# The group with the forget gate's columns first in block 2's mixer, and VectorE's half of a weight split one step later

### Which function is being tuned?

```python
def hybrid_mixer(xn, w_in, b_forget, ..., w_out, layer_idx):
    proj = xn @ w_in          # xn: rmsnorm(h, norm_mix)
    qa, ka, va, qb, kb, vb, fb, qc, kc, vc, gc = jnp.split(proj, ...)
    o = causal_block_attention(qa, ka, va, HEAD_DIM ** -0.5)
    ...
    log_f = jax.nn.log_sigmoid((fb + b_forget).astype(jnp.float32))
    cum = jnp.cumsum(log_f, axis=1).transpose(0, 2, 1)
    # logit[t, s] += cum[t] - cum[s]
    o_b = causal_block_attention(split_heads(qb, FOX_HEADS), split_heads(kb, FOX_HEADS),
                                 split_heads(vb, FOX_HEADS), FOX_DIM ** -0.5, cum)
    ...
    o_c = retention_chunkwise(qr, kr, split_heads(vc, RET_HEADS))
    ...
    return jnp.concatenate([o_a, o_b, o_c], axis=-1) @ w_out

def second_block(x, p, ...):
    h = x
    for i in range(DEPTH):    # 2 layers
        xn = rmsnorm(h, norm_mix[i])
        h = h + hybrid_mixer(xn, ...)
        ...                   # dense or expert MLP, then a gated projection
```

### Which lines change?

In both layers of block 2 `vf` is now the first group and `qkb` the second; the fine mode begins one group earlier, with `qkb`. The gate's work is spread over more steps on all three engines, and the wait for the norm's scale moves from `qkb`'s evacuation to `vf`'s. Separately, VectorE's lane is made with `late=True`: in fine mode, in both blocks, `take` only queues the two halves, and VectorE does the first at the end of the next tick and the second at the one after, where before it did the first within `take`. ScalarE and TensorE keep their lane's behaviour.

```diff
--- before.py
+++ after.py
@@ -76,29 +76,27 @@
 
 
 
-    def __init__(self, pieces, split):
-        self.pieces, self.split = pieces, split
+    def __init__(self, pieces, split, late=False):
+        self.pieces, self.split, self.late = pieces, split, late
         self.piece = self.cut = 0
-        self.side, self.flags, self.fine, self.second = [], set(), False, None
+        self.side, self.flags, self.fine, self.halves = [], set(), False, []
 
     def take(self, key):
         i = self.piece
         assert self.pieces[i][0] == key, (self.pieces[i][0], key)
-        self.rest()
+        self.rest(2)
         while self.cut < min(i + WR, len(self.pieces)):
-            self.split(self.cut, 0)
-            self.second = self.cut
-            if not self.fine:
-                self.rest()
+            self.halves += [(self.cut, 0), (self.cut, 1)]
+            self.rest(2 if not self.fine else 0 if self.late else 1)
             self.cut += 1
         self.piece += 1
         return i
 
-    def rest(self):
-
-        if self.second is not None:
-            self.split(self.second, 1)
-            self.second = None
+    def rest(self, n=1):
+
+
+        for _ in range(min(n, len(self.halves))):
+            self.split(*self.halves.pop(0))
 
     def tick(self):
         for g in list(self.side):
@@ -213,7 +211,7 @@
             up(("out1", l, n), dr["w_out"][l], n * 512, 512)
         mlp(("m1", l), None, dr["w_up"][l], dr["w_down"][l], 4096)
     for l in range(2):
-        for name, c0, n in (("qkb", 1536, 512), ("vf", 2048, 260), ("qa", 0, 512), ("ka", 512, 512), ("va", 1024, 512),
+        for name, c0, n in (("vf", 2048, 260), ("qkb", 1536, 512), ("qa", 0, 512), ("ka", 512, 512), ("va", 1024, 512),
                             ("qkc", 2308, 512), ("vgc", 2820, 512)):
             up(("in2", l, name), dr["w_in_2"][l], c0, n)
         for kp in range(2):
@@ -479,7 +477,7 @@
         tg, n2q = sig("tg", 2), sig("n2q", 1)
         par_a, par_v = sig("par_a", [("lame", 0), ("rth", 0)]), sig("par_v", [("lama", 0), ("lamd", 0), ("rtl", 0)])
         (lame, rth), (lama, lamd, rtl) = (par_a.part(x) for x in ("lame", "rth")), (par_v.part(x) for x in ("lama", "lamd", "rtl"))
-        e2 = sig("e2", 2, ("qkb", "vf", "qa", "ka", "va", "qkc", "vgc"), 2)
+        e2 = sig("e2", 2, ("vf", "qkb", "qa", "ka", "va", "qkc", "vgc"), 2)
         H2X = ("qb", "kb", "qa", "ka", "qkc")
         hx2, q2h, q2v, rot2 = sig("hx2", 2, H2X, 2), sig("q2h", 2, H2X), sig("q2v", 2, H2X[:-1]), sig("rot2", 2, 2)
         rcp2, dp2 = sig("rcp2", 2, 12), sig("dp2", 2, range(4, 12))
@@ -1024,7 +1022,8 @@
                 yield
 
             def fox_gate(l):
-                yield
+                for _ in range(3):
+                    yield
                 y = LF[:, 8:16]
                 pe.wait_ge(*lf.at(l))
                 bank(7)
@@ -1035,7 +1034,7 @@
                 yield
 
             def qkb_task(l):
-                for _ in range(4):
+                for _ in range(2):
                     yield
                 pe.wait_ge(*e2.at(l, "qkb", 1))
                 for name, src in (("qb", QB), ("kb", KB)):
@@ -1408,24 +1407,23 @@
 
 
             for l in range(2):
-                for kp, t in group(("in2", l, "qkb"), 512, banks=(2, 3)):
+                for kp, t in group(("in2", l, "vf"), 260):
                     if (kp, t) == (0, 0):
                         if l == 0:
                             half(("nm", 0), XN, 1, (tg.at(1), None))
                         else:
                             half(("nm", 1), X, 1, (xadd.at("pg", 0, 1, 1), None))
+                free[4], free[5] = lfe.at(l, 0), lfe.at(l, 1)
+                lane.side.append(fox_gate(l))
+                lane.tick()
+                lane.fine = True
+                for kp, t in group(("in2", l, "qkb"), 512, banks=(2, 3)):
                     if (kp, t) == (1, 0):
                         task = begin(qkb_task(l))
                 free[2], free[3] = e2.at(l, "qkb", 0), e2.at(l, "qkb", 1)
+                lane.side.append(attend2(l))
                 lane.side.insert(0, task)
                 lane.tick()
-                for kp, t in group(("in2", l, "vf"), 260):
-                    pass
-                free[4], free[5] = lfe.at(l, 0), lfe.at(l, 1)
-                lane.side.append(attend2(l))
-                lane.side.insert(0, fox_gate(l))
-                lane.tick()
-                lane.fine = True
                 for name in ("qa", "ka"):
                     b0 = 2 if name == "qa" else 4
                     for kp, t in group(("in2", l, name), 512, banks=(b0, b0 + 1)):
@@ -1773,7 +1771,10 @@
             def fox_gate(l):
                 for t in range(T):
                     act.wait_ge(*acc(("in2", l, "vf"), t))
+                    if t == 0:
+                        act.wait_ge(*(rsd.at("nm", 1) if l else rs0.at(0)))
                     act.mul(VB[:, t, :], PS[:, 4 + t, 0:256], rs[:, t:t + 1]).then_inc(*e2.inc(l, "vf", t))
+                yield
                 z = LF[:, 16:24]
                 act.wait_ge(*fe.at(l))
                 act.activation(z, z, ACT.Ln, bias=1.0).then_inc(*fl.inc(l))
@@ -1783,14 +1784,10 @@
             def qkb_task(l):
                 for t in range(T):
                     act.wait_ge(*acc(("in2", l, "qkb"), t))
-                    if t == 0:
-                        act.wait_ge(*(rsd.at("nm", 1) if l else rs0.at(0)))
                     act.mul(QB[:, t, :, 0:64], PS[:, 2 + t, 0:256].rearrange("p (h d) -> p h d", h=4), rs[:, t:t + 1])
                     act.mul(KB[:, t, :, 0:64], PS[:, 2 + t, 256:512].rearrange("p (h d) -> p h d", h=4),
                             rs[:, t:t + 1]).then_inc(*e2.inc(l, "qkb", t))
                     yield
-                yield
-                yield
                 for name, to in (("qb", QBT), ("kb", KBT)):
                     act.wait_ge(*hx2.at(l, name, 0))
                     act.copy(to[0:66, 0:2, :], PS[0:66, 6, :].rearrange("p (h m) -> p h m", h=2)).then_inc(*q2h.inc(l, name))
@@ -1958,23 +1955,22 @@
                     act.activation(H2, PS[:, 4, :], ACT.Silu).then_inc(*f_sil.inc(u))
 
             for l in range(2):
-                for i, kp, t in lane.up(("in2", l, "qkb")):
+                for i, kp, t in lane.up(("in2", l, "vf")):
                     if (kp, t) == (0, 0):
                         if l == 0:
                             two_norms()
                         else:
                             half(("nm", 1), 1, gain4(("nm", 1), 1))
                             norm(("nm", 1), xadd.at("pg", 0, 1, 1), None)
+                lane.side.append(fox_gate(l))
+                lane.tick()
+                lane.fine = True
+                for i, kp, t in lane.up(("in2", l, "qkb")):
                     if (kp, t) == (1, 0):
                         task = begin(qkb_task(l))
+                lane.side.append(attend2(l))
                 lane.side.insert(0, task)
                 lane.tick()
-                for _ in lane.up(("in2", l, "vf")):
-                    pass
-                lane.side.append(attend2(l))
-                lane.side.insert(0, fox_gate(l))
-                lane.tick()
-                lane.fine = True
                 for name, to in (("qa", QAT), ("ka", KAT)):
                     for i, kp, t in lane.up(("in2", l, name)):
                         if (kp, t) == (1, 0):
@@ -2083,7 +2079,7 @@
                 dve.wait_ge(*wh.at(i, h))
                 dve.tensor_tensor(WL[:, i % WR, c], slots[s][:, c], WH[:, i % WR, c].bitcast(F32), ALU.subtract).then_inc(*wl.inc(i, h))
 
-            lane = Lane(PIECES, split)
+            lane = Lane(PIECES, split, True)
 
             def half(key, h, gains, hi=XTH, lo=XTL, nch=4, b0=6):
                 for r in range(nch // 2):
@@ -2434,8 +2430,13 @@
                 dve.wait_ge(*fz.at(l))
                 dve.tensor_scalar(x, x, 0.0, None, ALU.min).then_inc(*own.inc())
                 dve.wait_ge(*own.now())
+                step = own.now()
+                yield
+                dve.wait_ge(*step)
                 dve.wait_ge(*fl.at(l))
                 dve.tensor_tensor(y, x, z, ALU.subtract).then_inc(*lf.inc(l))
+                yield
+                yield
                 dve.wait_ge(*fxc.at(l))
                 for t in range(T):
                     cu = PS[:, 7, 8 * t:8 * t + 4].unsqueeze(2)
```

### What did one profiled run look like?

The page is one execution under the profiler, slowest core; times in us unless marked ns, Lnnn a source line. Parts: engine busy times, 40 slices in busy tenths (PEclk is TensorE's granted clock), DMA queues, the critical chain, the costliest instruction groups (busy, mean ns, idle before and its releaser), DMA issues.

```text
span 2453.9 us, 29337 instructions
## 1 busy us (share of the span) xinstructions
PE 2405.1 (98%) x11568; PEld 1999.9 (81%) x11568; DVE 1757.4 (72%) x2125; ACT 1496.4 (61%) x1950; POOL 78.9 (3%) x103
## 2 busy tenths in 40 slices
PE   8999999999999999999999999999999999999998
PEld 6888888888888887778888777888888888888886
DVE  5655655566466556565555669999999999999997
ACT  5355544544555445554446558777878777777775
POOL 0000000000000000010000100000000000000000
PEclk9999999999999999999999999999999999999999
DMA  8453565544536554345555359999999999999992
GB/s 286 138 176 134 172 244 190 178 160 143 182 124 207 181 191 145 120 142 189 171 190 162 113 210 370 394 387 375 387 379 383 380 383 378 386 376 384 382 390 97
DMA packets 267947, 612.00 MB, mean 249 GB/s; under 512 B 12401, under 2 KB 17367, under 8 KB 267805
## 3 DMA queue, kind: packets, MB, share of 16 engines
q1 hardware_dynamic: 263324, 594.31, 68.3%
q0 software_dynamic: 4320, 15.49, 1.6%
q10 hardware_dynamic: 160, 0.27, 0.0%
HBM read 599.26 MB, written 11.01 MB: 249 GB/s over the span
## 4 chain that ended last, share of the span: by engine, by line
PE 90%; DVE 5%; ACT 3%; issue 1%; POOL 0%; DMA 0%; SPq 0%; ACTq 0%; DVEq 0%
PE PS L739 25%; PE PS L741 25%; PE PS L740 25%; DVE WL L2084 2%; PE PS L725 2%; PE PS L731 2%; PE PS L726 2%; ACT WH L1548 1%; PE PS L797 1%; PE PS L1272 1%; PE PS L842 1%; PE PS L806 1%; PE PS L926 1%; PE PS L912 1%; PE PS L881 1%
## 5 line engine op out<-in xcount | busy, mean ns | idle before, releaser
L2084 DVE TENSOR_TENSOR WL<-raw,WH 128x1024 fp32r<-128x1024 f32 (+2 forms) x796 | 930.7, 1211 | 351.3 <-ACT WH L1548 343.9
L1548 ACT CAST WH<-raw 128x1024 fp32r<-128x1024 f32 (+2 forms) x796 | 792.2, 1042 | 278.9 <-PE PS L741 277.3
L739 PE MATMUL PS<-WH,XTH 128*128 128x512 f32 (+2 forms) x2184 | 863.4, 395 | 0.0
L741 PE MATMUL PS<-WH,XTL 128*128 128x512 f32 (+2 forms) x2184 | 845.9, 387 | 0.0
L740 PE MATMUL PS<-WL,XTH 128*128 128x512 f32 (+2 forms) x2184 | 844.0, 386 | 0.0
L741 PEld LDWEIGHTS PS<-WH,XTL 128*128 128x128 f32 x2184 | 410.2, 188 | 85.3
L739 PEld LDWEIGHTS PS<-WH,XTH 128*128 128x128 f32 x2184 | 410.8, 188 | 80.9 <-issue 2.7
L740 PEld LDWEIGHTS PS<-WL,XTH 128*128 128x128 f32 x2184 | 411.1, 188 | 77.8
L2084 DVE TENSOR_TENSOR WL<-AR,WH 128x1024 fp32r<-128x1024 f32 x334 | 391.5, 1221 | 27.3 <-ACT WH L1548 26.6
L1548 ACT CAST WH<-AR 128x1024 fp32r<-128x1024 f32 x334 | 334.0, 1051 | 65.2 <-PE PS L741 65.1
L739 PE MATMUL PS<-WH,HTH 128*128 128x512 f32 x706 | 275.5, 390 | 1.4 <-DVE HTL L2695 1.4
(11 more groups left out here) (325 smaller groups left out, 1822.9 us busy)
## 6 DMA issues: line engine op xcount, KB each, us to landing
raw<-in_w_in SPq DMA_DIRECT2D x92, 1024.0 KB, 5.2
raw<-in_moe_w_gate SPq DMA_DIRECT2D x57, 1024.0 KB, 7.5
raw<-in_moe_w_up SPq DMA_DIRECT2D x57, 1024.0 KB, 7.8
AR<-in_moe_w_down SPq DMA_DIRECT2D x57, 1024.0 KB, 7.8
AR<-in_moe_w_gate SPq DMA_DIRECT2D x55, 1024.0 KB, 7.7
AR<-in_moe_w_up SPq DMA_DIRECT2D x55, 1024.0 KB, 7.9
raw<-in_moe_w_down SPq DMA_DIRECT2D x55, 1024.0 KB, 7.8
raw<-in_w_up SPq DMA_DIRECT2D x32, 1024.0 KB, 5.5
```

The costliest lines, as they stand in the source:

```text
L739: pe.matmul(o, lh, rh, start=start, stop=False, skip_group_check=True)
L741: return pe.matmul(o, ll, rh, start=False, stop=stop, skip_group_check=True)
L1548: act.copy(WH[:, i % WR, c], slots[s][:, c]).then_inc(*wh.inc(i, h))
L2084: dve.tensor_tensor(WL[:, i % WR, c], slots[s][:, c], WH[:, i % WR, c].bitcast(F32), ALU.subtract).then_inc(*wl.inc(i, h))
```

### What were the times without the change?

| | |
|---|---|
| median of 3 executions | 2456.28 us (2456.2 to 2457.76) |
| the profiled execution | 2455.25 us, its span 2453.9 us |
| TensorE (PE) busy | 2405.1 us, 98% of the span |
| VectorE (DVE) busy | 1757.4 us, 72% |
| ScalarE (ACT) busy | 1496.4 us, 61% |
| mean granted TensorE clock | 0.998 |
| mean of one half split of 128x1024 | DVE 1211 ns (L2084), ACT 1042 ns (L1548) |
| block 2's mixers begin at | about 953 us and 1311 us |

### What happened to the run time?

Run time stayed within half a per cent, down by 0.33%.

| | before | changed |
|---|---|---|
| median of 13 executions each, us | 2457.76 (2456.2 to 2462.46) | 2449.77 (2447.22 to 2453.95) |
| ratio, 95% interval | | 0.9967 [0.996, 0.9974] |
| the profiled execution, its span, us | 2455.25, 2453.9 | 2449.77, 2448.5 |
| mean granted TensorE clock of that execution | 0.998 | 0.997 |

The changed kernel is 8.0 us (0.33%) faster.

What follows compares the result with a forecast made beforehand. TensorE, busy for 98% of the span, was taken as the bound, with only its idle time to win. 3.9 + 1 - 2.4 - 1.5 = 1 us, plus 0.5 us for later halves, gave 2455.0 us, between 2451.0 and 2458.5.

Steps and rivals of the forecast that it cites:

- 1.0 us for the new order: Block 2's gate and mixer's start: 3.9 us of gate waits and 1 us of clock won, 2.4 and 1.5 us lost.
- The step that failed: Attention in both blocks: steps go ahead of a 1.2 us split; TensorE's waits there are short, 0.5 us won.
- The gate's columns first: Forget gate, both layers: TensorE's waits for the log gate and the cumulated sums, 2.7 and 1.2 us, both go.
- What it costs at the mixer's start: Ahead of the new input's transposes: shorter matmul cover and longer splits lose 2.4 us in layer one, 1.5 in the second.
- The rival: Mixer's start: longer idle lowers the clock, late splits hold up weight pieces; 2459 us. Slower by over 0.2%: chance 0.05.
- a clock dip behind the gate's wait: After the first of the forget gate's two waits the clock dips; without the waits perhaps 1 us more is won.

### Why was the prediction wrong?

The prediction was 2455.0 us, hardly faster, between 2451.0 and 2458.5 us. The kernel took 2449.77 us beside 2457.76 us: 8.0 us faster, where the terms of the forecast (1.0 us for the new order, 0.5 us for the later halves) added up to 1.5.

**Main cause of the gain.** It is VectorE's later halves: in a tick VectorE now does attention's small steps first and half a weight split behind them. With the later halves alone, and the old order of groups, the kernel took 2452.57 us beside 2457.92 us (0.9981 [0.9972, 0.999]), and again 2452.89 beside 2458.13 us on another occasion. With the new order alone it took 2456.43 us beside 2457.92 us, 0.9996 [0.9987, 1.0005]: no clear difference. The later halves alone thus give 5.2 to 5.4 of the 8.0 us; the rest, about 3 us, is what the new order adds on top, and it goes with the clock, as the table below shows.

**The step that failed: the size of the later halves.** The prediction had the mechanism, steps of attention ahead of a 1.2 us split. But it said that TensorE's waits there are short and took 0.5 us for the term. One by one they are short, 0.3 to 1.5 us, but there are ten in the two mixers, and over the span they sum to 3.1 + 2.1 + 1.4 + 0.5 = 7.1 us. With the later halves 0.7 us are left, both with and without the new order: 6.4 us gone, where the forecast had 0.5. Their cause was in the trace before as well: a circle of two engines. VectorE's mask and maximum of the scores stood behind a split that waits for ScalarE's cast; that cast stands behind ScalarE's exponential of the previous scores; and the next exponential waits for the mask. In the stretch of the mixer with most attention steps one round took 5.86 us, as the kernel before shows (start us, duration, engine and line; in brackets the idle time before and what ended it):

```profile
1040.71 1.16 PE L1109 MATMUL PS<-AR 128*128 128x128 f32 x8 [0.32 <-ACT AR L1826]
...
1043.17 0.51 ACT L1817 ACTIVATE AR<-AR,sm 128x256 f32<-128x256 f32 x1 [2.52 <-DVE sm L2491]
...
1045.23 1.23 DVE L2084 TENSOR_TENSOR WL<-raw,WH 128x1024 fp32r<-128x1024 f32 x1 [2.10 <-ACT WH L1548]
...
1046.57 1.16 PE L1109 MATMUL PS<-AR 128*128 128x128 f32 x8 [0.34 <-ACT AR L1826]
...
1049.03 0.51 ACT L1817 ACTIVATE AR<-AR,sm 128x256 f32<-128x256 f32 x1 [2.51 <-DVE sm L2491]
```

(1049.03 - 1043.17 = 5.86 us between exponentials.) VectorE and ScalarE each wait 2.1 to 2.5 us for the other once per round, though both were busy for under 60% of the stretch from 980 to 1060 us (44.9 and 46.4 of 80 us), and TensorE, whose product (L1109) needs a copy of ScalarE's, waits for it too. The same round in the changed kernel:

```profile
1038.50 1.05 PE L1108 MATMUL PS<-AR 128*128 128x128 f32 x8
1038.59 0.51 ACT L1814 ACTIVATE AR<-AR,sm 128x256 f32<-128x256 f32 x1 [2.07 <-DVE sm L2491]
...
1041.57 0.35 DVE L2515 SCALAR_TENSOR_TENSOR XN<-PS,sm,XN 128x128 f32<-128x128 f32 x1 [1.88 <-ACT XN L1830]
...
1043.44 1.05 PE L1108 MATMUL PS<-AR 128*128 128x128 f32 x8
1044.01 0.51 ACT L1814 ACTIVATE AR<-AR,sm 128x256 f32<-128x256 f32 x1 [2.08 <-DVE sm L2491]
```

TensorE's two products are 4.94 us apart, where they were 5.86 us apart (1040.71 to 1046.57), and no longer wait. The circle itself isn't gone: VectorE and ScalarE still wait 1.9 to 2.1 us for each other, and a round takes 5.42 us. But the split is out of it, and ScalarE's copy is ready at 1041.93, 1.5 us before TensorE's product starts; before it ended at 1046.51, just ahead of it. The Trainium skill, "Trainium Architecture — The Big Picture", section "Inside one NeuronCore", says that each engine has its own instruction stream and that engines synchronize only through semaphores. The trace agrees: TensorE's scores were there at about 990.28 us, VectorE masked them only at 991.65, behind the split that stood ahead in its stream, and nothing but the order within that stream was changed to let the mask go 0.65 us after the scores' start.

**What a half may do to the next tick.** With both halves taken at the end of the next tick the kernel took 2459.61 us beside 2457.92 us, and 2.1 us of waits at one product and 2.0 us at another stayed, with 2.3 us more at the transposes of the mixer's output: 6.4 us of the 7.1 us before. Its lower clock (0.995 in the mean against 0.997) made the time longer still. So it is the spreading, one half behind each tick's steps, and not the delay of the first half alone.

**The gate's columns first: right, a little too large.** The prediction took the two gate waits of 2.7 and 1.2 us away, 3.9 us. 0.3 us were left in the first profile of the changed kernel, but 1.0 us in its second one, in the one with the new order alone and in the one with the product put ahead, so 2.9 to 3.6 us went.

**What it costs at the mixer's start: right in cause and about in size.** The prediction said that 260-column matmuls cover less of the wait for the new input, and that wider splits stand ahead of the product it waits for: 2.4 us in the first layer and 0.9 + 0.6 in the second. Measured: 0.81 became 4.04 us, while an earlier wait for the same product went from 2.11 to 1.42 us, so 2.5 us in all; and 0.8 us in the second layer, the further 0.6 us not seen. With VectorE's product, which the wait is for, put ahead of the two half splits, the wait was 1.9 us and the kernel took 2447.85 us, so the splits are more than half of the wait; the part of the shorter cover wasn't measured by itself. The net of the new order's waits, forecast at 3.9 - 2.4 - 1.5 = 0 us, was 2.9 to 3.6 us won and 3.3 us lost: close to 0.

**The rival.** The prediction's way to 2459 us was that the longer idle time at the mixer's start makes the clock fall there too, and that late splits hold up a weight piece. The clock did fall at the mixer's start in the changed kernel, but to the same 0.97 of the stretch from 940 to 1075 us as before, and no wait of TensorE for a late split was added: the one wait for WL, 4.4 us, is in both kernels.

**The clock: the one place where the new order does count.** The prediction had 1 us for a clock dip behind the gate's wait. Here are the executions whose granted clock is on record. Within one kernel the time rises by 1.8 us for each 0.001 that the mean clock is lower (a line fitted to all 110 executions, each kernel with its own mean). The last two columns take the missing clock out, once at this 1.8 us and once in full, 2450 us times (1 - clock), or 2.45 us for 0.001:

| kernel | executions | mean us | mean clock | clock out at 1.8 us per 0.001 | clock out in full |
|---|---|---|---|---|---|
| before | 43 | 2458.2 | 0.9967 | 2452.3 | 2450.1 |
| new order alone | 11 | 2456.8 | 0.9975 | 2452.3 | 2450.7 |
| later halves alone | 22 | 2452.7 | 0.9959 | 2445.4 | 2442.7 |
| both halves at the next tick | 10 | 2459.6 | 0.9948 | 2450.3 | 2446.9 |
| changed | 19 | 2449.8 | 0.9976 | 2445.5 | 2443.9 |
| changed, product ahead of the splits | 5 | 2447.0 | 0.9982 | 2443.8 | 2442.6 |

With the clock taken out, the later halves are worth 6.9 us (7.4 in full), and the new order costs 0.1 us alone and on top of them (0.6 and 1.2 in full). The idle time says the same without any clock: TensorE's waits over the whole span sum to 41.0 us before, 41.5 with the new order alone, 34.7 and 35.4 us in the two profiles of the later halves alone, and 34.6 and 35.4 us in the two of the changed kernel. So the new order wins by the clock only: 1.5 us alone (0.0008 higher) and 3.1 us on top of the later halves (0.0017 higher). For the whole change -6.9 + 0.1 - 1.6 = -8.4 us, the difference of the means. The forecast's 1.0 us for it was near the 1.4 us between the means of before and new order alone, but partly by luck: the waits gave nothing, and the clock gave more than the 1 us that was counted.

The full price is too high: the changed kernel's first profile lacks 2.7 us of clock more than its second from 940 to 1075 us (0.97 against 0.99) and 3.5 us more from 1430 to 1500 us (0.95 against 1.00), 6.2 us in all, but its span is only 2.7 us longer (2448.5 and 2445.8 us).

What sets how often the clock falls was not isolated. That the gate's wait is what the new order spares the clock is likely, but not shown: in the stretches that hold that wait in the old order, 965 to 985 us and 1325 to 1345 us, the clock was below 1 (0.83 to 0.91) in three of the four profiles with the old order and in none of the four with the new one, yet the fourth with the old order also had 1.00 in both. The recorded clock is rounded to 0.001, and the executions were not all taken on one occasion, so shares of less than about a microsecond stay open, as does why the new order's share is larger on top of the later halves than alone.

### What carries over to other kernels?

- Short waits of the limiting engine are summed over all their lines before a term is called small. Here ten waits of 0.3 to 1.5 us held 7.1 us, and 6.4 of them went.
- In an engine's own stream, bulk work that waits for another engine belongs behind the small steps that this other engine waits for, one piece per step. The sign in the profile is the limiting engine waiting once per round for one of two other engines, both well under full. That these two wait for each other is no sign by itself: here they still do so for about 2 us per round in the changed kernel, and it costs TensorE nothing.
- For differences of a few microseconds the kernels are compared together with each execution's mean clock. Here a mean clock lower by 0.001 went with 1.8 us more.

### What did the runs show of the hardware?

The granted clock isn't the same in all executions of one kernel, and it explains most of their spread. The changed kernel's 13 first executions lay between 2447.2 and 2454.0 us; those with a mean clock of 0.999 took 2447.2 to 2447.7 us, the one with 0.996 took 2453.95 us. The level shows in the timeline of the changed kernel at the first mixer's start, behind TensorE's wait of 4.04 us:

```profile
958.46 0.42 PE L737 MATMUL PS<-WH,XTH 128*128 128x260 f32 x1
958.68 0.42 PE L738 MATMUL PS<-WL,XTH 128*128 128x260 f32 x1
...
961.13 0.28 PE L724 MATMUL PS<-WL,XTH 128*128 128x260 f32 x1
961.25 0.28 PE L723 MATMUL PS<-WH,XTH 128*128 128x260 f32 x1
```

The 260-column matmuls start 0.22 us apart at first and 0.12 us apart later: 1.2 and 2.4 GHz. The Trainium skill, "TensorE: Matmul & The Clock Gate", section "What's actually happening", names these two states of a gate that goes by how busy TensorE has been, and says that the number of slow matmuls differs from run to run of one kernel. The trace and the executions agree: from 1430 to 1500 us the granted clock was 0.95 in one profile of the changed kernel and 1.00 in the other, and behind the same gate's wait in the first layer, 1.77 us in the kernel before and 1.74 us with the later halves alone, it fell in the one profile and not in the other (0.91 and 1.00 from 965 to 985 us).

A stretch at the lower clock costs less when TensorE has to wait behind it anyway. In the two profiles of the changed kernel, first the one with the lower clock at the mixer's start, the gate's product starts 16.45 and 16.46 us after the transposes (955.40 and 955.80 us):

```profile
971.85 0.39 PE L1030 MATMUL PS<-sm,CF 128*128 128x4 f32 x2 [0.34 <-DVE sm L2437]
```

```profile
972.26 0.39 PE L1030 MATMUL PS<-sm,CF 128*128 128x4 f32 x2 [1.04 <-DVE sm L2437]
```

From 956 to 965 us the clock was 0.73 in the one and 0.85 in the other; the slower matmuls took up 0.7 us of the wait.
